# Two transformer blocks on eight cores: the first block's forgetting attention with its heads in pairs, 31 places for the own weights, and every low part on VectorE

## What was changed

The heads of the first block's attention go in pairs, an even and an odd one: their logits alternate between the rows 0 to 63 and 64 to 127 of TensorE, and their values between its two halves of columns, with 64 columns of `V` each where 128 were loaded and half of the result was dropped. The six groups become three pairs, with one copy of the values' high part and one of the low part for each pair. The 11 low parts of GpSimd go to VectorE. The own weights get 31 places, the ring of `XB` goes from 8 to 4, and a pair of its taps is done earlier. The last gains are fetched before the keys, and the scores wait for the keys alone.

```diff
-PAIR_AT = (4, 5, 6, 8, 10)
-XB_HELD = 8
-OWN_FETCHES = {8: 5, 9: 1, 10: 2, 11: 3, 12: 3, 13: 2, 14: 2}
+PAIR_AT = (4, 6, 8, 10)
+XB_HELD = 4
+OWN_FETCHES = {8: 6, 9: 1, 10: 2, 11: 3, 12: 3, 13: 2, 14: 2}
...
-        early = [at(f"early{n}", [P, BLK], o) for n, o in enumerate([22080 + 4096 * n for n in range(7)] + [115744, 126976])]
+        early = [at(f"early{n}", [P, BLK], o) for n, o in enumerate([22080 + 4096 * n for n in range(7)] + [115744, 126976, 8768])]
...
+        behind_b = at("behind_b", [P, BLK], 92960)
+        behind_skip = [at(f"behind_skip{n}", [P, BLK], 106528 + 4096 * n) for n in range(2)]
...
-        own_turn_of = tuple(range(14)) + tuple(range(14)) + tuple(range(10)) + (11, 12, 13) + (14, 15, 16, 17)\
-            + (18, 22, 19, 23, 20, 24, 21, 25) + (0, 1, 2, 3, 4, 5, 6)
+        own_place += [(behind_b[:, :], ln_hi, CT)]
+        own_place += [(behind_skip[n][:, :], s, 4) for n, s in enumerate((ln_lo, norm_turned))]
+        own_turn_of = tuple(range(16)) + (0, 1, 2, 3, 4, 5, 6, 11, 7, 8, 9, 10, 13, 14, 15)\
+            + (0, 1, 16, 2, 3, 17, 4, 5, 28, 18, 6, 11, 19, 29, 30, 7, 8, 20, 24, 9, 10, 21, 25, 22, 26, 23, 27, 0, 1)
...
-        POOL_EARLY, POOL_TILES = (7, 11, 15, 19, 23, 27, 31, 35), tuple(C0 - n for n in (9, 5, 1))
-        POOL_LOWS = POOL_EARLY + POOL_TILES
-
         def split_parts(b):
 
             return wh[:, b % SLOTS, :], wl[:, b % SLOTS, :]
 
         def low_part(b):
 
-            if b in POOL_LOWS:
-                return split_pool, POOL_LOWS.index(b) + 1
-            return split_lo, b + 1 - sum(n < b for n in POOL_LOWS)
+            return split_lo, b + 1
...
-        groups = [("first", 0, 0), ("second", 0, 0), ("second", 0, 1),
-                  ("first", 1, 0), ("second", 1, 0), ("second", 1, 1)]
+        groups = [("first", 0, 0), ("first", 1, 0), ("second", 0, 0),
+                  ("second", 1, 0), ("second", 0, 1), ("second", 1, 1)]
         FOX_GROUPS = len(groups)
+        FOX_PAIRS = FOX_GROUPS // 2
...
+        def written(g):
+
+            return (g + 1) // 2 if g < FOX_GROUPS else g - FOX_PAIRS
...
-                if j >= XB_HELD and j % 4 == 0:
-                    act.wait_ge(xconv, 3 * (j - 4))
+                if j >= XB_HELD and j % 2 == 0:
+                    act.wait_ge(xconv, 3 * (j - XB_HELD) + 6)
...
             def split(b0, j, i=0):
 
                 b = b0 + j + SLOTS * i
-                if b in POOL_LOWS:
-                    return
                 dve.wait_ge(split_hi, b + 1)
                 high, low = split_parts(b)
                 nc.vector.tensor_tensor(low, weights(b)[0], high.bitcast(F32), ALU.subtract).then_inc(split_lo, 1)
...
             peak(0)
+            peak(1)
             for s in range(8):
-                if 0 < s < FOX_GROUPS:
+                if s in (2, 4):
                     peak(s)
-                if s >= 3:
+                    peak(s + 1)
+                if s in (4, 6):
...
-                    pair_taps(PAIR_AT.index(j))
+                    pair_taps(PAIR_AT.index(j) + 1)
...
             nc.gpsimd.tensor_tensor(wl[:, 1, :], raw[:, 1, :], wh[:, 1, :].bitcast(F32), ALU.subtract).then_inc(split_lo, 1)
-            for b in POOL_EARLY[:2]:
-                split(b)
...
-            split(POOL_TILES[0])
...
+            pool.dma_start(gain_row[:, :], post_gains[3].partition_broadcast(P)).then_inc(late_rows, 16)
+            for q in range(QUADS):
+                pool.dma_start(fin_g[quarter(q), :], post_gains[4][QW * q:QW * q + QW].partition_broadcast(OWN))\
+                    .then_inc(late_rows, 16)
...
-            pool.wait_ge(y_prod, 2)
-            pool.dma_start(gain_row[:, :], post_gains[3].partition_broadcast(P)).then_inc(late_rows, 16)
-            for q in range(QUADS):
-                pool.dma_start(fin_g[quarter(q), :], post_gains[4][QW * q:QW * q + QW].partition_broadcast(OWN))\
-                    .then_inc(late_rows, 16)
...
-            def logits(g):
+            def added_rows(g):
 
                 kind, e, m = groups[g]
-                if g >= 2:
-                    pe.wait_ge(at_exp, g - 1)
                 n, w = len(members(g)), members(g)[0][2]
                 o = M[:, g % 2, :].rearrange("p (n k) -> p n k", n=n)
-                if kind != "mem":
-                    q = slice(0, P) if kind == "first" else slice(P, T)
-                    first = e + 4 * m
-                    mm(o, FS[:, q], FV[:, first:first + 2 * n - 1:2, 0:w], True, False)
-                    mm(o[:, :, w - P:], ident_r[:, :], mask[:, None, :].to_broadcast([P, n, P]), False, False)
+                q = slice(0, P) if kind == "first" else slice(P, T)
+                first = e + 4 * m
+                mm(o, FS[:, q], FV[:, first:first + 2 * n - 1:2, 0:w], True, False)
+                mm(o[:, :, w - P:], ident_r[:, :], mask[:, None, :].to_broadcast([P, n, P]), False, False)
+                return o
+
+            def fox_logits(g):
+
+                if g:
+                    pe.wait_ge(at_exp, g)
+                outs = [added_rows(g), added_rows(g + 1)]
+                n = len(members(g))
+                for i in range(n):
+                    for e in range(2):
+                        h, j, w = members(g + e)[i]
+                        r = slice(FOX_D * e, FOX_D * e + FOX_D)
+                        ins = mm(outs[e][:, i, :], QK[r, h // 2, P * j:P * j + P], QK[r, CT + h // 2, 0:w], False, i == n - 1)
+                        if i == n - 1:
+                            ins.then_inc(at_logit, 1)
+
+            def logits(g):
+
+                pe.wait_ge(at_exp, g - 1)
+                o = M[:, g % 2, :].rearrange("p (n k) -> p n k", n=TT)
                 for i, (h, j, w) in enumerate(members(g)):
-                    if kind == "mem":
-                        ins = mm(o[:, i, :], MQ[:, h, P * j:P * j + P], MK[:, h, :], True, True)
-                    else:
-                        r = slice(FOX_D * e, FOX_D * e + FOX_D)
-                        ins = mm(o[:, i, :], QK[r, h // 2, P * j:P * j + P], QK[r, CT + h // 2, 0:w], False, i == n - 1)
+                    ins = mm(o[:, i, :], MQ[:, h, P * j:P * j + P], MK[:, h, :], True, True)
                 ins.then_inc(at_logit, 1)
 
...
+            def fox_values(g):
+
+                pe.wait_ge(at_pt, g + 2)
+                if g:
+                    pe.wait_ge(at_lo, written(g))
+                for i in range(len(members(g))):
+                    for e in range(2):
+                        h, _, w = members(g + e)[i]
+                        r = slice(FOX_D * e, FOX_D * e + FOX_D)
+                        for kt in range(w // P):
+                            ins = mm(value_bank(g)[r, P * i:P * i + P], V[:, kt, FOX_D * h:FOX_D * h + FOX_D],
+                                     att_pt[:, e, w * i + P * kt:w * i + P * kt + P], kt == 0, kt == w // P - 1)
+                ins.then_inc(at_pv, 2)
+
             def values(g):
 
                 pe.wait_ge(at_pt, g + 1)
                 if g == FOX_GROUPS + 1:
                     pe.wait_ge(v_out, 2)
-                elif g:
-                    pe.wait_ge(at_lo, g)
+                else:
+                    pe.wait_ge(at_lo, written(g))
                 for i, (h, j, w) in enumerate(members(g)):
-                    vals, v = (MV, h) if groups[g][0] == "mem" else (V, h // 2)
                     for kt in range(w // P):
-                        ins = mm(value_bank(g)[:, P * i:P * i + P], vals[:, kt, P * v:P * v + P],
+                        ins = mm(value_bank(g)[:, P * i:P * i + P], MV[:, kt, P * h:P * h + P],
                                  att_pt[:, g % 2, w * i + P * kt:w * i + P * kt + P], kt == 0, kt == w // P - 1)
                 ins.then_inc(at_pv, 1)
...
-                if s < FOX_GROUPS:
-                    logits(s)
+                if s in (0, 2, 4):
+                    fox_logits(s)
...
-                    half_block(STREAM["mv"], 1, mh, ml, 0, s - 4, (lambda: values(s - 2)) if s == 7 else None)
-                if 2 <= s < 7:
-                    values(s - 2)
+                    half_block(STREAM["mv"], 1, mh, ml, 0, s - 4, (lambda: fox_values(s - 3)) if s == 7 else None)
+                if s in (3, 5):
+                    fox_values(s - 3)
...
                 if h == 0:
-                    pe.wait_ge(late_rows, 96)
+                    pe.wait_ge(fox_in, 16 * 3)
```

More of the change, by code:

```diff
@@ L216, in build @@
         junk = at("junk", [P, D], 75808)
-        XB = at("XB", [P, XB_HELD, 3 + TM], 8768)
+        XB = at("XB", [P, XB_HELD, 3 + TM], 13152)
         YO = at("YO", [P, GW], 17568)
@@ L248, in build @@
         SCO = at("SCO", [P, LISTS, KEYS], 0)
-        gain_row = at("gain_row", [P, D], 8768)
+        gain_row = at("gain_row", [P, D], 2304)
         XR = at("XR", [P, D], 12864)
@@ L271, in build @@
         keys = at("keys", [P, 16, KEYS], 0, base=xh_at)
-        rep_of = at("rep_of", [P, QUADS, P], 8192, base=xh_at)
+        rep_of = at("rep_of", [P, QUADS, P], 6400)
```

(75 more changed lines are left out.)

## The computation

```python
def forgetting_attention(q, k, v, log_f):          # first block, 8 heads of 64, 256 tokens
    for i in range(S // Q_BLOCK):                  # two blocks of 128 queries
        logits = einsum("bqhd,bkhd->bhqk", qb, kb) * scale
        logits = logits + cum[..., q0:kl, None] - cum[..., None, :kl]
        p = softmax(where(mask, logits, NEG_INF))
        outs.append(einsum("bhqk,bkhd->bqhd", p, vb))

def hybrid_mixer(h, ...):                          # first block
    u = silu(layer_norm(causal_depthwise_conv(a * sigmoid(g), conv_w, conv_b)))   # 31 taps
    return concatenate([u, forgetting_attention(q, k, v, log_f)]) @ w_out

def hybrid_mixer_2(n, w_in, ...):                  # second block
    z, xbc, dt_raw, sc_b, sc_c, sc_x = split(n @ w_in)
    xbc = silu(causal_dwconv(xbc, conv_ssd_w) + conv_ssd_b)                       # 4 taps
    ...                                            # state-space scan, gate, group norm
    return concatenate([y_ssd, y_sc]) @ w_out

def peer_ffn(n, w_q, sub_keys, expert_u, expert_v):    # second block: 16 experts of 16384 for each of 8 heads
    ...
```

## The kernel as it stood

| | |
|---|---|
| median of 3 runs | 615.61 us (615.55 to 628.39) |
| the profiled execution's own time | 615.1 us |
| its span (slowest core) | 613.1 us |
| TensorE / VectorE / ScalarE / GpSimd busy | 524.2 / 410.7 / 300.1 / 102.8 us |
| VectorE low parts (`wl`) | 112, 142.2 us busy |
| GpSimd low parts | 11, 27.9 us busy |
| chain of work that ended last | TensorE 60%, VectorE 15%, DMA 15%, ScalarE 3% |

### One profiled run, no edit

One profiled execution on the slowest core, in us unless ns is written; L12 is line 12 of the kernel. 1 busy time (PEld: TensorE's weight loads), 2 busy tenths in 40 slices (PEclk: granted clock), 3 DMA queues, 4 the chain that ended last, 5 costly groups with the idle time before them and its releaser, 6 DMA issues.

```text
span 613.1 us, 9660 instructions; the slowest of 8 cores (609.2 to 613.1 us)
## 1 busy us (share of the span) xinstructions
PE 524.2 (86%) x3745; PEld 416.5 (68%) x3745; DVE 410.7 (67%) x834; ACT 300.1 (49%) x568; POOL 102.8 (17%) x103
## 2 busy tenths in 40 slices
PE   6998999999999999999999999999999853333333
PEld 5988988788988888888888887886798541000000
DVE  3799899957869766766666668345495165945443
ACT  5669467667977545454544458354644112200001
POOL 2231120112000002200000000052211243243320
PEclk8999999999999999999999999999999995555555
DMA  7784562235422767777765661999848999999993
GB/s 226 248 264 160 173 219 104 86 122 171 138 104 88 241 218 238 219 247 243 237 229 181 177 202 37 291 306 330 279 168 257 311 344 336 326 336 339 340 335 111
DMA packets 33712, 137.68 MB, mean 225 GB/s; under 512 B 4004, under 2 KB 4532, under 8 KB 29572
## 3 DMA queue, kind: packets, MB, share of 16 engines
q1 hardware_dynamic: 28082, 101.71, 52.1%
q0 software_dynamic: 5376, 35.28, 17.0%
q10 hardware_dynamic: 210, 0.09, 0.1%
HBM read 136.92 MB, written 0.13 MB: 224 GB/s over the span
## 4 chain that ended last, share of the span: by engine, by line
PE 60%; DVE 15%; DMA 15%; ACT 3%; issue 2%; POOL 2%; DVEq 0%; POOLq 0%; ACTq 0%
PE AO L2072 27%; PE Y L2072 27%; DMA held<-in_experts,expert 8%; DVE CV L1312 7%; DVE wl L1176 4%; DMA held<-in_experts,last_rows 3%; PE M L2072 3%; DMA fin_g<-in_post 2%; DMA X<-in_x 1%; DMA raw<-in_stream 1%; POOL held L2055 1%; DVE equal_j L1786 1%; ACT wh L658 1%; PE M L2164 1%; PE M L2517 0%
## 5 line engine op out<-in xcount | busy, mean ns | idle before, releaser
L2072 PE MATMUL AO<-xhl,wh 128*128 128x256 f32 (+2 forms) x832 | 202.6, 323 | 2.1 <-ACT QK L744 0.8
L1176 DVE TENSOR_TENSOR wl<-raw,wh 128x1024 fp32r<-128x1024 f32 x112 | 142.2, 1274 | 56.2 <-ACT wh L658 55.5
L2072 PEld LDWEIGHTS AO<-xhl,wh 128*128 128x128 f32 x832 | 139.0, 191 | 16.2 <-issue 4.5
L658 ACT CAST wh<-raw 128x1024 fp32r<-128x1024 f32 x123 | 128.8, 1053 | 42.2 <-PE Y L2072 40.4
L2072 PE MATMUL AO<-xhl,wl 128*128 128x256 f32 (+1 forms) x544 | 149.4, 284 | 0.0
L2072 PEld LDWEIGHTS AO<-xhl,wl 128*128 128x128 f32 x544 | 103.2, 190 | 2.8
L2072 PE MATMUL Y<-held,spread 128*32 128x256 f32 x256 | 34.5, 634 | 60.1 <-DVE spread L1879 60.1
L2072 PEld LDWEIGHTS Y<-held,spread 128*32 128x32 f32 x256 | 6.5, 140 | 87.8 <-DVE spread L1879 87.8
L1870 DVE CUSTOM_DVE_ANT_0 dot_junk<-held,XR 128x1024 f32<-128x1024 f32 x32 | 39.2, 1226 | 34.9 <-DMA held<-in_experts,expert 33.6
L1312 DVE SCALAR_TENSOR_TENSOR CV<-UP,colp,CV 128x256 f32<-128x256 f32 x120 | 59.4, 548 | 1.2 <-ACT CV L763 0.9
L1953 POOL TENSOR_TENSOR wl<-raw,wh 128x1024 fp32r<-128x1024 f32 x11 | 27.9, 2540 | 150.1 <-ACT wh L658 150.1
(11 more groups left out here) (377 smaller groups left out, 820.1 us busy)
## 6 DMA issues: line engine op xcount, KB each, us to landing
raw<-in_stream SPq DMA_DIRECT2D x128, 512.0 KB, 4.5
early<-in_stream SPq DMA_DIRECT2D x34, 512.0 KB, 7.0
normed<-in_stream SPq DMA_DIRECT2D x11, 512.0 KB, 9.0
wide_raw<-in_stream SPq DMA_DIRECT2D x8, 512.0 KB, 17.5
rowg<-in_post SPq DMA_DIRECT2D x3, 512.0 KB, 5.1
X<-in_stream SPq DMA_DIRECT2D x3, 512.0 KB, 7.8
X<-in_x SPq DMA_DIRECT2D x2, 512.0 KB, 7.9
memx<-in_mem SPq DMA_DIRECT2D x1, 1024.0 KB
```

The source lines that it names most:

```text
L658: nc.scalar.copy(split_parts(b)[0], place).then_inc(split_hi, 1)
L1176: nc.vector.tensor_tensor(low, weights(b)[0], high.bitcast(F32), ALU.subtract).then_inc(split_lo, 1)
L2072: return nc.tensor.matmul(o, a, b, start=start, stop=stop)
```

## On the chip

Run time went down by 0.62%.

The changed kernel takes 612.23 us (median of 5 runs, 611.80 to 622.68) where the kernel before takes 616.07 us: a ratio of 0.9938, 95% interval 0.9921 to 0.9955. That is 3.8 us faster; 7.6 us were forecast.

The account below looks back on a forecast made before the run. VectorE and TensorE were taken to bound the kernel together up to about 123 us, then TensorE alone to 480 us, then the gather. 615.6 - 6.5 (pairs and low parts) - 1 (late part) gave about 608 us, range 602 to 614.

Parts of the forecast that it names:

- Step 1: Up to about 123 us VectorE (taps, low parts) and TensorE (weight blocks) bound the kernel together; afterwards TensorE alone to 480 us.
- Step 2: Early low parts, first stretch: each move frees about 0.9 us of VectorE; six or seven count, 5.5 to 6.5 us.
- Step 3: First stretch: pairs keep TensorE from taking back VectorE's gain; the two don't add up, together 6 to 7 us.
- term for the pairs: Logits and values of the first block's attention: halving both frees up to 5 us of TensorE.
- Step 4: The three late low parts lie where TensorE bounds, so moving them changes nothing.
- The forecast slower case: Ring of four XB tiles makes ScalarE wait for taps, softmax can't follow the pairs' bursts; time ends near 618 us.
- Step 5: Late part: the scores' 0.87 us wait for the gains goes and less is fetched last; about 1 us.

## Looking back

### Why the prediction was wrong

It forecast a gain of 7.6 us (608 us) and the gain was 3.8 us; the direction and the stage were right, the size was not.

**Main cause of the outcome.** The gain is in the main VectorE's, and VectorE was freed of less than forecast: 3.5 us instead of 5.5 to 6.5 us. With GpSimd's low parts moved to it and nothing else, the stretch up to the first output projection took 107.40 us where the kernel before took 110.40 and the changed one 107.40. The pairs halve logits and values, 13.4 to 6.8 us of TensorE, but most of that turned into idle time: run alone, they shortened the part that they touch, from the products of the first block's values to the output projection, from 55.5 to 54.5 us on the cores whose clock stayed at 1.00. The low parts alone brought it to 53.5 us, and there TensorE was busy for 53.4 of them; both together to 52.9 us, with TensorE busy for 48.3. TensorE then waits for ScalarE, ScalarE for the inverse sums that VectorE makes between taps, and at the end, 1.53 us on every core, for the last tap. With 16 taps left out of both kernels they lie 3.8 us apart in this part instead of 2.6, and the wait at the end is gone; 2.5 us of waiting for ScalarE remain, whose cause isn't separated.

**Step 1, two engines bound the stage: right, and not carried through.** From 90 to 105 us VectorE was busy for 15.00 and TensorE for 14.87 of 15 us, and without 16 taps the kernel before gained only 1.1 us in the part from the values to the output projection (55.5 to 54.4 us). After the change VectorE still had 15.00, TensorE 12.98. So of the 6.6 us of TensorE that logits and values need less, little came out: 1.0 us with the pairs alone, 0.6 us on top of the moved low parts.

**Step 2, a moved low part frees 0.9 us of VectorE, six or seven of them 5.5 to 6.5 us: the mis-sized term.** It was read from one place, where three taps took 3.41 us beside GpSimd's low part, 2.15 us too long. Over all of the stage, on one core, taps and the low parts that VectorE made already lost 8.8 and 2.0 us (taps 59.4 to 50.6 us; 23 low parts from 1308 to 1219 ns each), which is 1.8 us for each of the six moved ahead of the end of the taps, not 2.15. At a cost of 1.22 us each, 0.6 us are left, and 3.5 us in all (89.4 to 85.9 us). With the low parts moved and nothing else the taps took the same 50.6 us. The Trainium skill, "SBUF — State Buffer", section "SBUF: two separate sides", says that an instruction of VectorE with two inputs from SBUF and one of GpSimd that reads SBUF lock each other out of a shared pair of ports for the whole instruction. The trace agrees where the two meet (three taps 3.41 us instead of 1.26; a product of the scan 3.15 us beside a low part of 3.00, otherwise 0.94). A loss per meeting has to be counted over all meetings.

**Step 3, pairs and low parts together 6 to 7 us: wrong.** They brought 3.0 us in the changed kernel and 3.95 us when run without the new places and loads (106.45 us); from the values to the output projection both kernels took 52.9 us where the clock stayed, but it fell on three cores in the one and on one core in the other, and ahead of that part single executions scatter. The prediction said that the two gains do not add up, and they do not in full: from the values to the output projection 2.0 and 1.0 us alone, 2.6 us together. But it then took the larger of the two in full, on a VectorE term that was too large. Its term for the pairs, up to 5 us of TensorE, was too small by its own figures (half of 7 plus 4 to 5 us is 5.5 to 6) and by the measured 6.6 us; the sum did not use it.

**Step 4, the late low parts cost nothing because TensorE bounds there: wrong, 1.0 us on each core.** The last one stood in VectorE's queue ahead of the scan's products; VectorE waited 3.50 us for its high part, while before GpSimd did that waiting. Behind the next pair of taps instead, the stretch went back from 102.60 to 101.50 us. The forecast slower case, a ring of four XB tiles that makes ScalarE wait, did not come: the loss was there with a ring of eight, and went with a ring of four.

**Step 5, about 1 us late: right in kind.** The wait for the gains was 0.87 us on one core; from the query vector to the first scores it went from 6.35 to 5.65 us (6.35 to 7.65 us in the kernels with the late loads, 5.60 to 5.65 us in the three with the early ones). The rest of the difference lies in the gather (109.30 to 108.05 us), and the other kernels without the new places show 108.15 to 108.80 us as well, so no part of the change is shown to be its cause.

**Not foreseen: the clock.** The idle time that the pairs made stands just ahead of the column sums of the convolution. On three of eight cores the granted clock fell there to a mean of 0.66 to 0.76, and the eight matmuls of the sums took 3.19 to 3.65 us instead of 1.97. With the pairs alone it fell on four of eight cores; with the low parts alone and in the kernel before on none. A core on which it fell needed 54.5 to 54.6 us from the values to the output projection instead of 52.9, so the fall cost 1.7 us there; the two cores that ended last in this execution kept 1.00, so the fall did not set its time. With 16 transposes in the wait no core fell in the profiled execution, and all eight took 52.9 us. With that and the low part put behind the taps, the kernel took 610.78 us, a ratio of 0.9900 (0.9865 to 0.9935) to the kernel before; the changed kernel's is 0.9938 (0.9921 to 0.9955), so the two are not told apart by their times.

### What to carry to other kernels

Where two engines are full in the same stretch, work taken from one of them is worth little until the other gives way (here 1.0 us of 5.7): look for the one whose last instruction the next stage waits for, and relieve it first. Work moved to an engine that is half idle still has a place in its queue; put it behind what others wait for, not where its input comes late. A loss by contention is read from the sum over all instructions concerned, not from the worst meeting. And a stage is read from where the change begins: ahead of it the cores scatter by more than the pairs are worth.

### What the runs showed of the hardware

Two row halves of TensorE do work side by side: 16 logits of 64 rows took 1.16 us alternating between the halves, eight took 1.16 us on one half, and 48 matmuls of values on column halves took 3.4 us instead of 6.6. The Trainium skill, "TensorE: Matmul & The Clock Gate", section "Part 3: Packing small matmuls — row/col tiling", says that matmuls on different tiles of the array run at the same time; the trace agrees, with factors of 2.0 and 1.9.

On core 6 TensorE was busy for 3.80 us from 110 to 115 us at a granted clock of 1.00; from 115 to 120 us the clock was 0.66 in the mean, between its two levels (1.2 and 2.4 GHz). Of the cores with more idle time (busy 3.27 to 3.28 us there) core 1 fell to 0.67, while 2, 4 and 7 kept 1.00, so what decides it stays open. In the three kernels with pairs and without the transposes TensorE stood for 1.52 to 1.53 us ahead of the column sums on each of 24 cores, and on 8 of them the sums then took 2.90 to 3.65 us; on the 40 cores of the five other kernels that wait was 0.28 us or none, and the sums took 1.89 to 1.97 us.
